# Up weights of the experts fetched as one 4 MB transfer per expert, with the ring places rotated

**Profiler page.** One profiled execution on the slowest core, in us unless ns is written; L12 is line 12 of the kernel. 1 busy time (PEld: TensorE's weight loads), 2 busy tenths in 40 slices (PEclk: granted clock), 3 DMA queues, 4 the chain that ended last, 5 costly groups with the idle time before them and its releaser, 6 DMA issues.

```text
span 2689.4 us, 45095 instructions
## 1 busy us (share of the span) xinstructions
PE 2573.9 (96%) x18906; PEld 1871.9 (70%) x18906; DVE 1397.7 (52%) x2794; ACT 786.0 (29%) x1496; POOL 0.2 (0%) x4
## 2 busy tenths in 40 slices
PE   7999989999999998999999999999999999999998
PEld 7999868999999877999766643333357884333333
DVE  7874874786784674764233414433354631344323
ACT  4341444344332353432243211111133331111110
POOL 0000000000000000000000000000000000000000
PEclk8999989999999998999899999999999999999999
DMA  9876311675776420554221499999982247999998
GB/s 372 309 277 273 146 49 64 265 299 204 287 294 235 173 79 3 219 220 188 79 95 63 184 419 427 427 427 427 428 338 81 106 168 323 428 428 427 427 428 347
DMA packets 72642, 701.53 MB, mean 261 GB/s; under 512 B 8816, under 2 KB 11504, under 8 KB 11760
## 3 DMA queue, kind: packets, MB, share of 16 engines
q1 hardware_dynamic: 72432, 698.54, 64.3%
HBM read 697.46 MB, written 1.05 MB: 260 GB/s over the span
## 4 chain that ended last, share of the span: by engine, by line
PE 81%; DMA 10%; DVE 4%; ACT 2%; issue 1%; SPq 0%; DVEq 0%; ACTq 0%
PE ps L1474 13%; DMA ring<-slabs 10%; PE ps L925 10%; PE ps L1707 9%; PE ps L1706 9%; PE ps L1705 9%; PE ps L1499 6%; PE ps L916 4%; PE ps L1514 4%; PE ps L1269 2%; PE ps L1684 1%; PE ps L1712 1%; PE ps L907 1%; PE ps L892 1%; PE ps L1436 1%
## 5 line engine op out<-in xcount | busy, mean ns | idle before, releaser
L1705 PE MATMUL ps<-arena_parts 128*128 128x256 f32 x2032 | 572.6, 282 | 0.0
L1706 PE MATMUL ps<-arena_parts 128*128 128x256 f32 x2032 | 571.0, 281 | 0.0
L1707 PE MATMUL ps<-arena_parts,ring_parts 128*128 128x256 f32 x2032 | 571.0, 281 | 0.0
L1707 PEld LDWEIGHTS ps<-arena_parts,ring_parts 128*128 128x128 f32 x2032 | 390.1, 192 | 0.0
L1706 PEld LDWEIGHTS ps<-arena_parts 128*128 128x128 f32 x2032 | 382.1, 188 | 0.2
L1705 PEld LDWEIGHTS ps<-arena_parts 128*128 128x128 f32 x2032 | 381.5, 188 | 0.2
L3476 DVE TENSOR_TENSOR ring_parts<-ring,arena_parts 128x2048 fp32r<-128x2048 f32 x140 | 319.2, 2291 | 111.5 <-ACT arena_parts L1900 110.9
L1900 ACT CAST arena_parts<-ring 128x2048 fp32r<-128x2048 f32 x140 | 265.7, 1906 | 299.7 <-DMA ring<-slabs 292.5
L925 PE MATMUL ps<-h,ring 128*128 128x256 f32 (+1 forms) x1152 | 265.9, 387 | 2.0 <-DVE h L3468 1.8
L1474 PE MATMUL ps<-ring,arena 128*64 128x512 f32 x1088 | 247.1, 597 | 16.9 <-DMA ring<-slabs 12.7
L3300 DVE TENSOR_TENSOR x<-ps,x 128x544 f32<-128x544 f32 x256 | 173.6, 720 | 163.8 <-PE ps L1514 110.7
(11 more groups left out here) (431 smaller groups left out, 2876.6 us busy)
## 6 DMA issues: line engine op xcount, KB each, us to landing
ring<-slabs SPq DMA_DIRECT2D x278, 1024.0 KB, 5.4
ring<-slabs SPq DMA_DIRECT2D x128, 2048.0 KB, 16.2
more<-slabs SPq DMA_DIRECT2D x60, 2048.0 KB, 16.2
more<-slabs SPq DMA_DIRECT2D x4, 1024.0 KB, 24.5
arena<-aside SPq DMA_DIRECT2D x2, 1024.0 KB, 13.6
h<-aside SPq DMA_DIRECT2D x2, 1024.0 KB, 7.8
x<-xT SPq DMA_DIRECT2D x1, 1024.0 KB, 5.7
outT<-x SPq DMA_DIRECT2D x4, 256.0 KB, 2.6
```

The costliest lines, as they stand in the source:

```text
L1705: nc.tensor.matmul(out, w_hi, v_hi, start=start, stop=False, skip_group_check=True)
L1706: nc.tensor.matmul(out, w_hi, v_lo, start=False, stop=False, skip_group_check=True)
L1707: return nc.tensor.matmul(out, w_lo, v_hi, start=False, stop=stop, skip_group_check=True)
```

**Timings so far.**

- time, median of 3 runs: 2698.15 us
- time of the profiled execution: 2691.22 us
- its span: 2689.4 us
- granted TensorE clock, mean: 0.981
- TensorE (PE) busy: 2573.9 us (96%)
- VectorE (DVE) busy: 1397.7 us (52%)
- ScalarE (ACT) busy: 786.0 us (29%)
- HBM read: 697.46 MB, 260 GB/s over the span
- chain that ended last: PE 81%, DMA 10%, DVE 4%, ACT 2%
- transfers of 1024 KB into `ring`: 278, median 5.4 us from issue to landing
- transfers of 2048 KB into `ring` / `more`: 128 / 60, median 16.2 us

**Computes.**

```python
DEPTH, N_EXPERTS, TOP_K, D_EXPERT = 2, 32, 2, 512
def hier_moe(h, w_grp, b_grp, w_rt, b_rt, w_up, w_down):
    ...
    def expert_block(args):
        xb, e = args
        gate_up = xb @ w_up[e]
        a, u = jnp.split(gate_up, 2, axis=-1)
        return (jax.nn.silu(a) * u) @ w_down[e]
    ...
def second_block(...):
    for i in range(DEPTH):
        h = h + (fox_attention(...) if i == 0 else hgrn2_recurrence(...))
        h = h + hier_moe(rms_norm_2(h, moe_norm[i]), ...)
    return h[:, N_META:]
```

**Patch.** From expert 3 on, the four up slabs of an expert are one transfer of 4 MB with rows of 32 KB per partition, in HBM as in the ring. `slabs_at` gives the number of slabs of the transfer that begins at a slab (0 where none begins). Before it issues, SyncE waits for all four places; both up halves wait for the one semaphore. Where the stage begins at place 4, the order of the ring places from the 13th slab of the stage on is rotated so that the four are neighbours; where it begins at 0 they already are. Experts 0 to 2, the down weights and the computation stay as they are.

```diff
--- before.py
+++ after.py
@@ -202,16 +202,29 @@
     return plan[i][0] in ("eup", "edown") and plan[i + 1:i + 2] and plan[i + 1][0] in ("eup", "edown") and i % 2 == 0
 
 
+def slabs_at(plan, i):
+
+    for first, size in ((i - i % 4, 4), (i - (i + 2) % 4, 4)):
+        if first >= 0 and plan[first][0] == "eup" and plan[first][2] > 2 and plan[first][3:5] == (0, 0) and first <= i < first + 4:
+            return size if i == first else 0
+    if i and paired(plan, i - 1):
+        return 0
+    return 2 if paired(plan, i) else 1
+
+
 def places(plan):
 
-    out, at, n = [], 0, 0
+    out, at, n, start = [], 0, 0, 0
     for i, s in enumerate(plan):
         n = (n + 1 if i and plan[i - 1][0] in ("eup", "edown") else 0) if s[0] in ("eup", "edown") else 0
-        if s[0] in ("eup", "edown") and n // 2 % 6 >= 4:
+        expert = s[0] in ("eup", "edown")
+        if expert and n // 2 % 6 >= 4:
             out.append(RING + 2 * (n // 2 % 6 - 4) + n % 2)
-        else:
-            out.append(at % RING)
-            at += 1
+            continue
+        start = at % RING if expert and n == 0 else start
+        turned = expert and n >= 12 and start == RING - 4
+        out.append((start + (0, 4, 6, 2)[n // 2 % 6] + n % 2) % RING if turned else at % RING)
+        at += 1
     return out
 
 
@@ -228,9 +241,10 @@
 
     count, out = [0] * (RING + 4), []
     for i, p in enumerate(place):
-        second = i and paired(plan, i - 1)
-        count[p - 1 if second else p] += 0 if second else 1
-        out.append((p - 1 if second else p, 16 * count[p - 1 if second else p]))
+        if slabs_at(plan, i):
+            first = p
+            count[first] += 1
+        out.append((first, 16 * count[first]))
     return out
 
 
@@ -455,8 +469,10 @@
     slabs = np.zeros((len(plan), P, SLAB), np.float32)
     for i, s in enumerate(plan):
         v = slab_array(s, a)
-        if paired(plan, i) or (i and paired(plan, i - 1)):
-            slabs[i - i % 2:i - i % 2 + 2].reshape(P, 2, SLAB)[:, i % 2] = v
+        n = slabs_at(plan, i)
+        first, width = (i, n) if n else (first, width)
+        if width > 1:
+            slabs[first:first + width].reshape(P, width, SLAB)[:, i - first] = v
         else:
             slabs[i, :, :v.shape[1]] = v
     return {
@@ -588,15 +604,14 @@
                 sp.dma_start(const[:, CONST_EARLY:], ap["const"][:, CONST_EARLY:]).then_inc(s["tables_in"], 16)
 
             def load(i):
-                if before_it[i] is not None:
-                    name, value = free[before_it[i]]
-                    sp.wait_ge(s[name], value)
-                if paired(plan, i):
-                    if before_it[i + 1] is not None:
-                        name, value = free[before_it[i + 1]]
+                n = slabs_at(plan, i)
+                for earlier_one in before_it[i:i + n]:
+                    if earlier_one is not None:
+                        name, value = free[earlier_one]
                         sp.wait_ge(s[name], value)
-                    both = ap["slabs"][i:i + 2].rearrange("n p w -> (n p w)").rearrange("(p w) -> p w", p=P)
-                    sp.dma_start(slab_place(i, 2).rearrange("p n w -> p (n w)"), both).then_inc(slot_loaded[place[i]], 16)
+                if n > 1:
+                    together = ap["slabs"][i:i + n].rearrange("n p w -> (n p w)").rearrange("(p w) -> p w", p=P)
+                    sp.dma_start(slab_place(i, n).rearrange("p n w -> p (n w)"), together).then_inc(slot_loaded[place[i]], 16)
                     return
                 w = slab_width(plan[i])
                 sp.dma_start(slab_place(i)[:, 0, 0:w], ap["slabs"][i, :, 0:w]).then_inc(slot_loaded[place[i]], 16)
@@ -617,7 +632,7 @@
                             sp.wait_ge(s["pe_step"], marks.value("pe_step", (q, "htok", 5)))
                         sp.dma_start(aside[hh].rearrange("p k n -> p (k n)"), ap["aside"][2 * stages[q][1] + hh])\
                             .then_inc(s["aside_in"], 16)
-                elif not (i and paired(plan, i - 1)):
+                elif slabs_at(plan, i):
                     load(i)
                 if i == RING + 1:
                     load_tables()
```

**Outcome.** Slower: a run takes 0.73% more time than it did.

The kernel takes 2716.28 us (median of 4 runs, 2712.29 to 2716.99) against 2697.78 us for the kernel before in the same comparison (median of 4): 18.5 us slower by the medians, ratio 1.0073 with a 95% interval of 1.006 to 1.0085. The profiled executions, both faster than these medians, span 2710.5 and 2689.4 us, 21.1 us apart. The lines of the kernel file moved by 15: up products are L1489 (before L1474), down products L1514 (L1499), the adding of results L1529 (L1514).

A forecast was written before the change was run, and what follows sets the result against it. The prediction took the expert stages to be bound by the transfers, with the DMA engines full at 427 GB/s. Its terms, 8 + 5 + 8 - 10 = +11 us, gave 2709 us, range 2697 to 2717.

The forecast's parts named there:

- gap at the start, first stage: First expert stage: SyncE waits for four free places, 6.3 us of full rate plus some 2 us until bytes flow: 8 us.
- gap at the start, second stage: Second expert stage: only expert 0's lower half must be read before the four places are free: about 5 us lost.
- work behind the last landing, both stages: Stage ends: TensorE does one half of the last expert that it used to hide: about 4 us per stage.
- higher rate, both stages: Expert stages: longer rows save about 0.2 us per expert for 4 MB, 28 to 29 times: about 5 us per stage.
- The premise: Expert stages: transfers bind after the start-up, DMA engines full at 427 GB/s, TensorE idle 5 us in 50.
- The start: Stage starts: expert 3's transfer waits for four free places, costing 8 us in the first stage, about 5 in the second.
- The rate: Expert stages: each doubled transfer takes about 0.2 us less (5.1 to 4.9 us for 2 MB), about 5 us per stage.
- The end: Stage ends: both halves of the last expert wait for the whole 4 MB, 4.9 us later; about 4 us per stage.
- The other side: Expert stages: 0.6 us saved per expert, 17 us per stage, TensorE's idle limiting it; near 2690 us; chance of faster 0.11.

**Why the prediction had the direction right and the size too small.**

The prediction: 2709 us, from +8 and +5 us for gaps at the starts of the two expert stages, +8 us for work left at their ends, and -10 us for a higher transfer rate. Measured: 2716.3 us by the median, and 0.73% over the kernel before in its own comparison, which is 2717.8 us on the 2698.15 us the forecast started from: just past its range of 2697 to 2717 us. By the two traces:

| term | forecast, us | measured, us |
|---|---|---|
| gap at the start, first stage | +8 | +8.3 |
| gap at the start, second stage | +5 | +4.7 |
| work behind the last landing, both stages | +8 | +9.8, and +1.7 in this execution |
| higher rate, both stages | -10 | -4.3 |

The terms measured add up to 20.2 us of the 21.0 us by which the two stages grew. The missing 0.8 us lies at the end of the second: the last expert's 4 MB landed 3.8 us later behind the mark than its lower half did before, where the bytes moved put it 2.6 us behind, and 0.4 us of that the kernel before had spent there waiting for the down weight.

**The main cause of the slowdown is that the larger transfer both waits for more places and makes TensorE wait for more bytes, in a stage whose length is set by the transfers.** The late starts cost 13.0 us (5.0 of them by the rotated places alone) and the work left over at the ends 9.8 us, against 4.3 us won by the rate. From the start of the second group of 32 up products (the mark) to the start of the last 24 down products, the first stage grew by 11.0 us and the second by 10.0 (430.9 to 441.9 and 431.3 to 441.3 us), which is nearly all of the 21.1 us between the profiled spans.

**The premise (right, with one row read too widely).** That the transfers set the length held: before the change they moved 426 to 429 GB/s in every 50 us from 1550 to 1950 us. That TensorE idles 5 us in 50, as the prediction says of the stage after its start-up, holds only late: from 1600 to 1800 us it was busy throughout, and its idle time came past 1800.

**The start (right).** Expert 3's up transfer may go out only when four ring places are free. It went out at 1552.86 us; before, its halves went out at 1539.04 and 1546.97. The queue had run dry 7 us earlier, when the down pair ahead of it landed. Bytes added up over 5 us windows from 10 us ahead of the second 32 up products put the kernel 8.3 us of full rate behind (the bytes missing, divided by 427 GB/s) by 10 us past them in the first stage, and 4.7 in the second by 15 us past them. With the rotated places alone and all transfers at 2 MB the first stage grew by 5.0 us and the second by nothing, so in the first stage the rotation, which gives expert 3 places that are freed later, is about 5 of the 8 us.

**The rate (the step that failed).** The prediction priced a doubled transfer at 0.2 us saved, from a row of 410 GB/s between 20 and 40 us of the program beside 427 GB/s in the expert stage. That row mixes transfers of other kinds (1184 of its 2354 packets are under 512 bytes), and the difference was carried on from 16 KB rows to 32 KB rows. Landings two experts apart went from 29.37 to 29.20 us: 0.085 us per expert. Between 1600 and 1950 us the queue moved 429 GB/s after and 427 before. In bytes, a stage wins back 2.2 us (first: 8.3 us behind, then 6.0 at the end) and 2.1 us (second). The price was over twice too high, 10 us against 4.3, and that term is most of the miss. The Trainium skill, page "DMA: Bandwidth & Descriptors", section "Where 436 GB/s comes from", names 435 GB/s as the ceiling of the 16 ports into SBUF. The trace agrees: no steady stretch of either kernel passes it (427 and 429 GB/s, 431 from 1800 to 1940 us after the change). By that ceiling an estimate of what was there to be won is 2%.

**The end (right in kind, a little small, and told too narrowly).** Both halves of expert 31 wait for one landing, and the last down products begin 10.46 us after it, where they began 10.54 us after the landing of the upper half alone. The lower half landed one 2 MB transfer, 4.9 us, later, so 4.9 us per stage is left over (read from the chain in the first stage, taken as the same in the second); the prediction said 4. In the second stage of the profiled execution expert 31's first 16 products took 5.35 us instead of 3.65: the granted clock was 0.69 over 2681.8 to 2687.3 us (1.2 instead of 2.4 GHz for some 3.4 us of it), behind a 2.2 us wait for that landing. That is the 1.7 us of the table; no other trace of this study shows it at that place. What the prediction told as a matter of the last expert is one of all of them: with 4 MB landings TensorE runs 4.9 us later against the transfers, the same lateness is handed on from expert to expert, and it is paid once, at the end. With 4 MB for experts 5 to 30 and only the last expert in pairs, a stage was still 5 to 6 us longer than before, since TensorE makes up only 1.2 us per expert (13.4 against 14.6 us). With the last five in pairs, so 4 MB for experts 5 to 26, the chain waits for the transfers again at the end, and the stages are 3.1 and 2.4 us over.

**That the cause is these two waits and not the 4 MB transfer as such** is shown by the kernel with large transfers for experts 16 to 26 only: 430.1 and 430.9 us per stage, 0.8 and 0.4 under the kernel before. By then the queue reaches far enough ahead (a 2 MB transfer issued between 1650 and 1800 us landed 16 us later before the change, and 25 us later past 1800) that an issue some 5 us later leaves no gap. Where the large transfers began at expert 5 instead, with 2.6 to 4.0 us left in the queue when those of experts 6 to 8 went out, 2.6 to 2.8 us were lost.

**The other side** (a merged transfer saves 0.6 us of fixed cost, and the time ends near 2690 us; its own terms, 21 us of costs less 13 us a stage, come to 2693) did not come: the measured 0.085 us per expert is a seventh of that.

Left open: with 4 MB for experts 5 to 26 the last expert's upper half landed 3.2 and 2.6 us later behind the mark than before, though in bytes the queue was only 1.7 and 1.3 us behind; by that landing 0.7 and 0.5 MB more had moved than before. Why it landed so late is not shown. How short a queue costs a gap is not settled either: with 4 MB from expert 5 on, in the first stage, expert 5's transfer went out with some 3.5 us left in the queue and lost nothing, expert 8's with 4.0 us and lost 0.9.

**What to carry to other kernels.**

Merging transfers that already stream near the full rate buys little (here 0.085 us for 4 MB) and coarsens two waits: the issue waits for the last of all the places, and the consumer for the last of all the bytes. Price both at the edges of the stage, where the queue is short and where nothing is left to hide behind, and merge only where the queue reaches well past the added delay. The Trainium skill, page "DMA: Bandwidth & Descriptors", section "Rules for kernel authors", asks for 128 partitions and 1 MiB or more per transfer to reach the highest bandwidth; the traces agree that there is little above: 427 GB/s with 2 MB, 429 with 4 MB for two thirds of the bytes.

**What the runs showed of the hardware.**

A 2 MB transfer that found the queue empty landed 7.6 to 8.1 us after its issue, and one in the stream takes 4.9 us of it: where the queue ran dry here, some 3 us went by besides the wait itself. Going from rows of 16 KB to 32 KB for two thirds of the bytes raised the steady rate by 0.4 to 0.6% (427 to 429 GB/s, landings 29.37 to 29.20 us apart).
